# First expert's rows gathered by fp32 matmuls from the residual, with eleven unread matmuls before the ranking

**Profiler page.** The page is one execution under the profiler, slowest core; times in us unless marked ns, Lnnn a source line. Parts: engine busy times, 40 slices in busy tenths (PEclk is TensorE's granted clock), DMA queues, the critical chain, the costliest instruction groups (busy, mean ns, idle before and its releaser), DMA issues.

```text
span 1477.7 us, 20171 instructions
## 1 busy us (share of the span) xinstructions
PE 1425.5 (96%) x7551; PEld 1227.5 (83%) x7551; DVE 1155.2 (78%) x1045; ACT 910.9 (62%) x825; POOL 80.9 (5%) x101
## 2 busy tenths in 40 slices
PE   6989999999998999999899999999999999999997
PEld 6989888888888998887788888888888888888875
DVE  6899755555545998754788888988989888898997
ACT  6433545554444444554677777777777787777775
POOL 1410000000000510000500000000000000000100
PEclk9999999999999999999899999999999999999999
DMA  9496353565653555537799999999999999999990
GB/s 292 141 358 226 126 191 110 171 199 173 199 187 127 172 166 191 171 114 296 275 393 378 385 395 363 392 386 375 395 363 394 384 375 394 361 399 383 383 370 29
DMA packets 189096, 413.13 MB, mean 280 GB/s; under 512 B 8719, under 2 KB 94063, under 8 KB 189039
## 3 DMA queue, kind: packets, MB, share of 16 engines
q1 hardware_dynamic: 184078, 397.62, 74.7%
q0 software_dynamic: 3216, 12.58, 2.2%
q10 hardware_dynamic: 1744, 2.13, 0.4%
HBM read 397.10 MB, written 15.20 MB: 279 GB/s over the span
## 4 chain that ended last, share of the span: by engine, by line
PE 64%; issue 23%; DVE 7%; ACT 3%; DMA 2%; POOL 1%; POOLq 0%; ACTq 0%; SPq 0%; DVEq 0%
PE bank L1550 20%; PE bank L1552 20%; PE bank L1551 20%; DVE WL L1121 3%; DMA arena<-in_w_xkv 1%; DVE arena L1166 1%; PE bank L1874 1%; ACT WH L833 1%; PE bank L1567 1%; PE bank L1776 0%; PE bank L1795 0%; DMA xrows<-ysb 0%; PE bank L1881 0%; DVE arena L1257 0%; DVE XL L1259 0%
## 5 line engine op out<-in xcount | busy, mean ns | idle before, releaser
L1441 DVE TENSOR_TENSOR WL<-arena,WH 128x2048 fp32r<-128x2048 f32 x262 | 597.1, 2292 | 81.0 <-ACT WH L1047 81.0
L1047 ACT ACTIVATE WH<-arena 128x2048 fp32r<-128x2048 f32 x262 | 502.8, 1919 | 127.5 <-PE bank L1552 127.4
L1550 PE MATMUL bank<-WH,XH 128*128 128x512 f32 x1008 | 397.0, 394 | 2.8 <-DVE XL L1259 2.0
L1552 PE MATMUL bank<-WH,XL 128*128 128x512 f32 x1008 | 392.8, 390 | 0.0
L1551 PE MATMUL bank<-WL,XH 128*128 128x512 f32 x1008 | 392.4, 389 | 0.0
L1121 DVE TENSOR_TENSOR WL<-arena,WH 128x2048 fp32r<-128x2048 f32 (+1 forms) x109 | 247.6, 2274 | 115.6 <-ACT WH L833 115.6
L833 ACT ACTIVATE WH<-arena 128x2048 fp32r<-128x2048 f32 (+1 forms) x109 | 206.1, 1894 | 75.0 <-PE bank L1552 63.5
L1550 PEld LDWEIGHTS bank<-WH,XH 128*128 128x128 f32 x1008 | 189.3, 188 | 43.1 <-DVE XL L1259 2.9
L1552 PEld LDWEIGHTS bank<-WH,XL 128*128 128x128 f32 x1008 | 189.2, 188 | 39.9
L1551 PEld LDWEIGHTS bank<-WL,XH 128*128 128x128 f32 x1008 | 189.4, 188 | 38.0
L1550 PE MATMUL bank<-XH,WH 128*128 128x256 f32 x576 | 165.1, 287 | 8.8 <-DVE XL L1143 6.2
(11 more groups left out here) (245 smaller groups left out, 1390.2 us busy)
## 6 DMA issues: line engine op xcount, KB each, us to landing
arena<-in_w_moe_gu SPq DMA_DIRECT2D x128, 1024.0 KB, 5.6
arena<-in_w_moe_down SPq DMA_DIRECT2D x88, 1024.0 KB, 7.2
arena<-in_w_moe_gu SPq DMA_DIRECT2D x96, 512.0 KB, 6.0
arena<-in_w_in SPq DMA_DIRECT2D x28, 1024.0 KB, 5.1
arena<-in_w_ffn_gu SPq DMA_DIRECT2D x44, 512.0 KB, 4.5
arena<-in_w_xkv SPq DMA_DIRECT2D x16, 1024.0 KB, 5.8
arena<-in_w_ffn_down SPq DMA_DIRECT2D x11, 1024.0 KB, 5.0
xrows<-hTl POOLq DMA_DIRECT2D x1, 8192.0 KB, 29.8
```

The source lines that it names most:

```text
L1047: a.activation(WH[:, (NA + i) % HL, :], raw[s], ACT.Copy).then_inc(hi_ready, 1)
L1441: v.tensor_tensor(WL[:, (NA + i) % HL, :], raw[(i % NM) % RING_M], WH[:, (NA + i) % HL, :].bitcast(F32), ALU.subtract).then_inc(lo_ready, 1)
L1550: te.matmul(out, ah, bh, start=start, stop=False)
L1552: return te.matmul(out, al, bh, start=False, stop=stop)
```

**Old kernel.**

| what | number |
|---|---|
| median of three runs | 1479.22 us |
| the profiled execution: its own time, and its span | 1479.41 us, 1477.7 us |
| TensorE busy, share of the span | 96% |
| first weight matmul of the experts (the first after the gather) begins | 718.01 us |
| gather matmuls: first begins, and VectorE begins the first low part | 710.57 us, 715.25 us |
| granted TensorE clock 697 to 705 us, 712 to 718 us, 718 to 724 us | 1.00, 0.66, 1.00 |
| gathering matmuls: time from one to the next before 715.7 us, and from 716.15 us on | 0.21 us, 0.12 us |
| from one 128x512 fp32r matmul to the next at full clock | 0.23 us |
| wait of TensorE ahead of the experts' first product (L1550, XH against WH), all experts | 2.8 us |
| fp32 matmul instruction of 256 columns (L1776), and fp32r of 256 and of 512 columns | 379 ns, 287 ns, 394 ns |
| VectorE, 128x1024 gain and rstd onto xn; 128x2048 low part of a weight unit | 1.28 us, 2.27 us |

**Task.**

```python
def rmsnorm(x, g):
    xf = x.astype(jnp.float32)
    y = xf * lax.rsqrt(jnp.mean(xf * xf, axis=-1, keepdims=True) + EPS)
    return (y * g.astype(jnp.float32)).astype(x.dtype)

def moe_swiglu(h, w_router, b_router, w_gu, w_down):
    B, S, D = h.shape
    tok = h.reshape(B * S, D)
    logits = tok @ w_router + b_router
    top_v, top_i = lax.top_k(logits, TOP_K)
    gates = jax.nn.softmax(top_v, axis=-1)
    combine = jnp.sum(jax.nn.one_hot(top_i, N_EXPERTS) * gates[..., None], axis=1)
    out = jnp.zeros((B * S, D), jnp.float32)
    for e in range(N_EXPERTS):
        out = out + combine[:, e:e + 1] * swiglu(tok, w_gu[e], w_down[e])
    return out.reshape(B, S, D)

# layer 1:  h = rmsnorm(x, g_ffn[1]);  x = x + moe_swiglu(h, ...)
```

**Modification.** The product of residual and rstd and gain is no longer what is gathered. The one-hot matrix `PM` is fp32 and holds rstd in place of one; TensorE multiplies the residual `xs` with it in plain fp32 (16 matmuls of 128 columns, two for each of eight chunks of features), and the gain is applied as ScalarE and VectorE take the rows out of PSUM, one chunk at a time. The copies `xnh` and `xnl` are gone. `xn`, still needed by the scatter, is made later: its first half behind the expert selection, its second half behind the low parts of the gather. Eleven fp32r matmuls of 512 columns, whose output is not read, stand between the transposes of the logits and the wait for the selection.

```diff
+WARM = 11
@@ storage
-        xnh = MH[:, :].rearrange("p (t d) -> p t d", t=NT)
-        xnl = ML[:, :].rearrange("p (t d) -> p t d", t=NT)
-        PMr = hTh[:, 1, :].rearrange("p (t s) -> p t s", t=NT)
@@ ScalarE, after ("xo", 1, 3)
-                    def xn_hi(t):
-                        act.wait_ge(xn_ready, 2 * XN["ffn", 1] + t + 1)
-                        a.activation(xnh[:, t], xn[:, t], ACT.Copy).then_inc(xnh_ready, 1)
-                    xn_hi(0)
                     hi(NA + 1)
...
                     a.activation(cnts[:, 3:4], cnts[:, 2:3], ACT.Silu).then_inc(tab_ready, 1)
-                    xn_hi(1)
@@ ScalarE, gather_hi
-                    a.activation(XH[:, 2 * b:2 * b + 2, 0:P], gathered(b), ACT.Copy).then_inc(g_hi, 1)
+                    for c in range(2):
+                        ins = a.activation(XH[:, 2 * b + c, 0:P], gathered(b)[:, c, :], ACT.Copy,
+                                           scale=gcol("ffn", 1, 2 * b + c))
+                    ins.then_inc(g_hi, 1)
@@ VectorE
-                    xn_with_gain(0)
...
             v.tensor_tensor(SEL, F1, F2, ALU.add).then_inc(sel_ready, 1)
-            xn_with_gain(1)
+            xn_with_gain(0)
...
-                ins = v.tensor_scalar(PMr[:, t, :], iota[:, :], slotT[:, t, 0:1], None, ALU.is_equal)
-            ins.then_inc(PMr_ready, 1)
-            for t in range(NT):
-                dve.wait_ge(xnh_ready, t + 1)
-                v.tensor_tensor(xnl[:, t], xn[:, t], xnh[:, t].bitcast(F32),
-                                ALU.subtract).then_inc(xnl_ready, 1)
+                ins = v.tensor_scalar(PM[:, t, :], iota[:, :], slotT[:, t, 0:1], rs[:, norm_id("ffn", 1), t:t + 1],
+                                      ALU.is_equal, ALU.mult)
+            ins.then_inc(PM0_ready, 1)
@@ VectorE, gather_lo
-                    v.tensor_tensor(XL[:, 2 * b:2 * b + 2, 0:P], gathered(b),
-                                    XH[:, 2 * b:2 * b + 2, 0:P].bitcast(F32), ALU.subtract).then_inc(g_lo, 1)
+                    for c in range(2):
+                        kk = 2 * b + c
+                        ins = v.scalar_tensor_tensor(XL[:, kk, 0:P], gathered(b)[:, c, :], gcol("ffn", 1, kk),
+                                                     XH[:, kk, 0:P].bitcast(F32), ALU.mult, ALU.subtract)
+                    ins.then_inc(g_lo, 1)
             gather_lo(range(4), lambda b: b + 1)
+            xn_with_gain(1)
@@ TensorE
             done(ins, ("logits",))
+            for i in range(WARM):
+                te.matmul(bank[4][:, :], XH[:, 0, 0:P], XH[:, 0:2, :].rearrange("p c s -> p (c s)"), start=True,
+                          stop=True)
             pe.wait_ge(sel_ready, 5)
...
-            def gather(b, first=False):
-                for c in range(2):
-                    k = 2 * b + c
-                    o = bank[GATHER_BANK[b]][:, c * 2 * P:c * 2 * P + 2 * P].rearrange("p (a s) -> p a s", a=2)
-                    for i, (src, t) in enumerate(((xnh, 0), (xnh, 1), (xnl, 0), (xnl, 1))):
-                        if first and b == 0 and c == 0 and i >= 2:
-                            pe.wait_ge(xnl_ready, t + 1)
-                        ins = te.matmul(o, src[:, t, k * P:k * P + P],
-                                        PMr[:, t, :].unsqueeze(1).to_broadcast([P, 2, P]), start=(i == 0),
-                                        stop=(i == 3))
-                ins.then_inc(bank_full[GATHER_BANK[b]], 1)
-            pe.wait_ge(xnh_ready, NT)
-            pe.wait_ge(PMr_ready, 1)
-            for b in range(4):
-                claim(("gather", b))
-                gather(b, True)
+            pe.wait_ge(PM0_ready, 1)
+            for b in range(4):
+                ps = claim(("gather", b))
                 for c in range(2):
+                    kk = 2 * b + c
+                    for t in range(NT):
+                        ins = te.matmul(ps[:, c * 2 * P:c * 2 * P + P], xs[:, t, kk * P:kk * P + P], PM[:, t, :],
+                                        start=t == 0, stop=t == NT - 1)
+                done(ins, ("gather", b))
```

More of the change, by code:

```diff
@@ L387, in trunk @@
         silu_done, h_ready, hT_hi, hT_lo = (sem(n) for n in ("silu_done", "h_ready", "hT_hi", "hT_lo"))
-        tab_ready, xnh_ready, xnl_ready, wr_hi, wr_lo, route, ex_ready, sel_ready = (sem(n) for n in (
-            "table_ready", "xnh_ready", "xnl_ready", "wr_hi", "wr_lo", "route", "ex_ready", "sel_ready"))
+        tab_ready, wr_hi, wr_lo, route, ex_ready, sel_ready = (sem(n) for n in (
+            "table_ready", "wr_hi", "wr_lo", "route", "ex_ready", "sel_ready"))
         zero_ready, rq_ready, lgT_ready = sem("zero_ready"), sem("rq_ready"), sem("lgT_ready")
@@ L395, in trunk @@
             "y_evicted", "y_stored", "early_go", "early_in", "early_added"))
-        nit_ready, cur_ready, PM_ready, PMr_ready, PT_ready, g_hi, g_lo, y_hi, y_lo, out_ready, stored = (
-            sem(n) for n in ("nit_ready", "cur_ready", "PM_ready", "PMr_ready", "PT_ready", "gather_hi",
+        nit_ready, cur_ready, PM_ready, PM0_ready, PT_ready, g_hi, g_lo, y_hi, y_lo, out_ready, stored = (
+            sem(n) for n in ("nit_ready", "cur_ready", "PM_ready", "PM0_ready", "PT_ready", "gather_hi",
                              "gather_lo", "y_hi", "y_lo", "out_ready", "stored"))
```

**Outcome.** New time over old: 0.9982, so close to no change.

The changed kernel takes 1474.43 us (median of ten runs, 1473.62 to 1476.93); the kernel before, in ten runs beside it, 1477.83 us (1475.91 to 1479.43). The ratio is 0.9982, with a 95% interval of 0.9973 to 0.9990: a gain of 0.18%, clear of zero, whose interval lies on both sides of the 0.2% that the forecast took as its bound. By the medians alone it is 3.40 us, or 0.23%.

What follows compares the result with a forecast made beforehand. TensorE, waiting for routing until 718 us, then hardly again, was taken as the bound; earlier logits, ranking and gather bring the first weight matmul 3.9 us forward. Allowing for clock falls, 3.6 us was taken: 1475.6 us, range 1474.5 to 1478.0.

Steps and rivals of the forecast that it cites:

- the 0.2% that the forecast took as its bound: Whole kernel: bound between chance classes, faster by over 0.2% 0.62, within 0.2% 0.34, slower 0.04.
- That the gain would reach the end: From 718 us on TensorE hardly waits again, so whatever the first expert's start gains should reach the end.
- The 2.8 us: In front of the experts' first products: TensorE's remaining wait, with hardly any other from 718 us on.
- The forecast of 3.9 us for the stretch: Routing before the experts: first weight matmul moves from 718.01 to about 714.1 us, 3.9 us.
- The slots: Expert selection: slotT comes at 708.6 us rather than 709.34, since VectorE is busy with xn's first half until 708.55.
- if they hold the clock: Wait before ranking: if the eleven matmuls hold TensorE's clock, ranking takes about 0.75 us instead of 1.49.
- The size for the whole, 3.6 us: Whole kernel: gain taken as 3.6 us; 2 to 3 us remain if the clock falls for part of the gather.
- faster by over 0.2%: Whole kernel: outcome class of a gain above 0.2%, given chance 0.62.
- within 0.2% at 0.34: Whole kernel: outcome class of a time within 0.2% of the kernel before, given chance 0.34.
- The slower way: Selection and gather: clock falls at 705.8 us all the same, eleven matmuls reach about 709, gather 6.9 us; 1480.5 us.

**Why the prediction was right in its mechanism, and where it missed.**

The cause of the measured gain, from 1477.83 to 1474.43 us in the medians: the stretch from the start of rstd (GpSimd's factor for each row's norm) to the experts' first weight matmul fell from 14.95 to 11.00 us in the traces, and the 760 us behind it, bound by TensorE, kept all of that. More than half of it, 2.26 us, hangs on TensorE's clock, once the rest of the change is there: with the whole change but without the eleven unread matmuls the 32 gather instructions ran at half clock, 6.75 us instead of 3.84, the stretch took 13.26 us and the kernel 1476.65 us. The eleven matmuls alone, on the old gather, gave 14.24 us and 1477.41 us, which cannot be told from the kernel before. The rest, 1.69 us, comes from the work taken off VectorE and the new order; it was not taken apart further, and in that trace it holds a ranking at full clock too.

Point by point:

- That the gain would reach the end was right. From the first weight matmul of the experts to the end of the span there were 759.69 us before and 759.43 us after. The stage is bound by TensorE, more closely than the forecast had it. The 2.8 us that the forecast put in front of the experts' first products is the wait ahead of that group of matmuls in the whole kernel, and 2.0 us of it lie ahead of 718 us; from 718 us on, TensorE's waits for other engines and for issue come to 1.3 us in 760 (0.8 us for low parts of weights, 0.3 us for the gathered rows, 0.2 us for issue).
- The forecast of 3.9 us for the stretch, from TensorE held at full clock, was right: 3.95 us measured. Its terms: the logits were taken 1.34 us after rstd instead of 1.93 us (0.59 us, forecast 0.6); the slots (slotT, made from the ranks) came 5.26 us after rstd instead of 6.28, with ranking matmuls of 0.84 us instead of 1.44 (forecast 0.75); the 32 gather instructions took 3.84 us (forecast 3.7); and VectorE's low parts, not the gather, set the start, in four banks of 0.56 us each (2.23 us; forecast 0.5 each), of which the experts wait for three.
- The slots gained more than forecast: 1.02 us against 0.74. The forecast had VectorE write xn from 4.21 to 5.49 us after rstd and the slots wait for its end; it began at 4.07 us and the slots followed at 5.26 us. In return the two one-hot operations, which now also multiply, took 0.60 us instead of 0.48, and the four banks 0.56 us each instead of 0.5, so that the errors nearly cancelled: that 3.9 meets 3.95 so closely is in part luck.
- The step that missed is "if they hold the clock", which the sum took as a yes or a no. It is a matter of the execution. Seven of the ten runs of the change lie at 1473.62 to 1474.66 us and three at 1476.39 to 1476.93 us. The three long ones have a mean granted clock of 0.991 or 0.992, the seven short ones 0.993 or 0.994. That they are executions in which the clock fell in the gather is my reading; no trace of one was taken, and a mean over the span does not say where. With five matmuls instead of eleven all ten runs are at 1474.96 us or more, and the trace shows the gather at half clock; with two more in the last gap all ten are at 1473.81 to 1474.70 us.
- The size for the whole, 3.6 us, was near the 3.40 us of the medians. The chance of 0.62 for "faster by over 0.2%" asked for 2.96 us in the ratio, and the ratio of all runs gives 0.18%, so that by a hair the less likely class, within 0.2% at 0.34, came. The sum started from 1479.22 us, three runs of the kernel before; ten runs of it have their median at 1477.83 us and range over 3.5 us. That is also why 1474.43 us lies 0.07 us below the range of 1474.5 to 1478.0 us though the gain was slightly under its forecast. The kernel before is not always as slow as in its profiled execution, where the clock was at half from about 705.9 to 716.1 us: the mean granted clock of that execution was 0.988, and of 38 later runs of the same kernel on two chips two had 0.988 and all others 0.989 to 0.992. A forecast that reads the gain off that one execution takes it too large. Where the clock fell in the untraced runs is open.
- The slower way, the clock falling under the eleven matmuls themselves for a time of 1480.5 us, did not come in any of the five traces that have them: each shows a granted clock of 1.00 from the logits to the end of the ranking matmuls. Its sum was too high besides: with a fall at 705.8 us only the last four or five of the eleven would run at 0.43 us each, and they would end near 708 us and not 709, so that this way too would have come out about 1 us lower.

The Trainium skill bears on this: "TensorE: Matmul & The Clock Gate", in "HAM oscillation — how this bites in real kernels", tells that waits between batches of matmuls put the next batch on the slow clock. The traces agree: 6.75 us for the 32 gather instructions behind 3.00 us of idleness and a sparse ranking, 3.84 us behind the filled wait. The same page of the Trainium skill, in its Part 1, says of the number of slow matmuls that it is "run-variable". The runs here agree in kind: ten executions of the changed kernel have mean granted clocks of 0.991 to 0.994. Between kernels the place of the fall differs as well: with TensorE idle for 3.58 us behind the logits the clock fell 2.8 us after rstd in the trace of the kernel before, and with 3.00 us about 5.4 us after it in that of the change without the matmuls.

**What to carry to other kernels.**

Where the bound engine waits on a chain of small operations, price its next batch at both clocks: here the same 32 instructions took 3.84 or 6.75 us, and the experts' first weight matmul came 2.26 us earlier or later for it, more than the 1.69 us of the rest of the change. In this case unread matmuls in the wait paid where they reached almost to its end (five, with 1.64 us of it left, gave 1476.28 us; eleven, with 0.28 us left, 1474.43 us), and where the way from there to the real batch held only a short wait, of 0.64 us; on the old gather, with waits of 1.44 and 0.75 us behind them, they gave 1477.41 us, which is no gain. And when such a thing is measured, look at the spread of the runs and not at one trace: the changed kernel shows two groups, seven runs and three, 1.7 us or more apart, and one profile shows only one of them. The mean granted clock of each run, where it is on record, tells at no cost whether the profiled execution is a typical one.

**What the runs showed of the hardware that was not expected.**

- The clock did not fall at a fixed place of the program. After the same work it was at half from about 705.9 us on before (0.86 granted in 703 to 707 us, 0.50 in 707 to 709), while the changed kernel without the eleven matmuls, in which TensorE stood idle for 3.00 us in front of the ranking (3.58 us before), was granted 1.00 in 703 to 707 us and 0.53 in 707 to 709.
- Nor did it take one long wait. With VectorE's first half of xn put back ahead of the logits TensorE waited 0.85 us ahead of the ranking and 0.46 us ahead of the gather, and the granted clock was 0.90 in 707 to 709 us and 0.50 in 709 to 711. With a weight part of VectorE put off it was 0.56 in 722 to 725 us, behind a wait of 1.88 us with matmuls before it that had no gap since 712.88 us.
- Plain fp32 matmuls were no dearer here than the split form: 16 of 128 columns stand as 32 instructions that take 3.84 us in all, 0.12 us from one start to the next, and the fp32r gather matmuls of 256 columns, also 32, start 0.12 us apart at full clock. So in this gather the new form saved TensorE nothing; it saved VectorE the two subtractions.
- Small GpSimd operations took several times as long beside large ones of VectorE. The same 128x16 addition took 1.07 us before, beside VectorE's 128x1024 subtractions, and 0.23 us after; the pair of 128x8 adds took 2.61 and 2.60 us in both, beside the 128x2048 weight part, and 0.48 us when it came again. One run bears on the pair: with the weight part moved behind the low parts of the gather, the same pair took 0.49 us both times, and GpSimd began its last index operation 8.84 us after rstd instead of 10.93. Spans of GpSimd are rough, and this is one execution; it lies off the path.
